# Two norms at the end of a transformer block from one pass of column sums, and narrower weight splits

## The diff under test

The squares of the last product stage are made one block late on ScalarE. VectorE makes, beside each chunk of `x`, the square weighted with (final weight squared + EPS), so that one accumulation over 512 columns gives the sums for the final norm and for the norm after it. The context's squares are made and summed earlier, beside the second feed-forward part, and its inverse root is taken ahead. Layer 0's norm multiplies by the final weight times its own scale; the final-normed `x` itself is written after that. Apart from this, the high and low halves are made only of the rows and columns that products read (half of an attention-branch block, three quarters of a block of the last feed-forward part, 32 columns of the time-step block, 48 of the low-rank gate block), and the time-step products move 32 columns instead of 256.

```diff
+def used(what):
+    rows = {"attn_branch": 4, ("ffn_out", 2): FC - 2 * KC}.get(what, KC)
+    cols = SSM_HEADS if what == "dt" else G1W if isinstance(what, tuple) and what[0] == "gla_g1" else UC
+    return slice(0, rows), slice(0, cols)
+def square_of(b, c):
+    return b.part[(0, 1, 3)[c % 3]][:]
...
 # TensorE
-                        last = three(out[:, a * UC:(a + 1) * UC], [h[:, k0 + k, o:o + P] for h in x],
-                                     [w[s][:, k, :] for w in (b.whi, b.wlo)], k == 0, k == kc - 1)
+                        last = three(out[:, a * UC:a * UC + width], [h[:, k0 + k, o:o + P] for h in x],
+                                     [w[s][:, k, 0:width] for w in (b.whi, b.wlo)], k == 0, k == kc - 1)
...
-    norm_sum(S)
+        if p == 1:
+            pe.wait_ge(R.sems["ctx_summed"], KC - 1)
+            mm(bank[6][:, 0:S], ones, b.part[2][:, S:T2], start=True, stop=True).then_inc(*R.made("ctx_sum_ready"))
+    def both_sums(within):
+        pe.wait_ge(*R.next("stat_read"))
+        g["norms"] += 1
+        pe.wait_ge(R.sems["both_summed"], KC - 3)
+        mm(bank[4][:, :], ones, b.part[2][:], start=True, stop=False)
+        within()
+        for c in (KC - 2, KC - 1):
+            pe.wait_ge(R.sems["final_square"], c + 1)
+            pe.wait_ge(R.sems["weighted_square"], c + 1)
+            last = mm(bank[4][:, :], ones, square_of(b, c), start=False, stop=(c == KC - 1))
+        last.then_inc(*R.made("sum_ready"))
...
         if i == 0 and which == 0:
-            keep_on(3, bank[7])
-            column_sums(t)
-            block()
+            both_sums(block)
...
 # ScalarE
-        nc.scalar.copy(b.whi[u % SPL][:], b.raw[pos % RAW][:]).then_inc(*R.made("hi_ready"))
+        rows, cols = used(ring[pos][0])
+        nc.scalar.copy(b.whi[u % SPL][:, rows, cols], b.raw[pos % RAW][:, rows, cols]).then_inc(*R.made("hi_ready"))
...
+    def squares_of(k):
+        for c in range(2 * k, 2 * k + 2):
+            R.n["evac"] += 1
+            act.wait_ge(R.sems["chunk_taken"], R.value("evac"))
+            if c >= 3:
+                act.wait_ge(R.sems["both_summed"], max(1, c - 3))
+            fn(square_of(b, c)[:, 0:S], b.x[:, c, 0:S], ACT.Square).then_inc(*R.made("final_square"))
+    def final_squares(k):
+        if k:
+            squares_of(k - 1)
+        if k == 3:
+            tables()
+            act.wait_ge(R.sems["ctx_sum_ready"], 1)
+            inverse(b.rstd[:, S:T2], bank[6][:, 0:S], eps)
+            squares_of(3)
...
-        stage(4, taken_squares(S) if n == 6 else None)
-    tables()
-    rstd(S, D, ahead=False)
+            if p == 1:
+                ctx_square(k)
+        stage(4, final_squares if p == 2 else None)
+    split()
+    act.wait_ge(*R.next("sum_ready"))
+    inverse(b.rstd[:, 0:S], bank[4][:, S:T2], eps_squared).then_inc(*R.made("rstd_ready"))
+    inverse(b.sg[0][:, 0:S], bank[4][:, 0:S], eps, "stat_read").then_inc(*R.made("final_inverse"))
...
 # GpSimd: the context's squares beside the second part, then both kinds of squares
+    for c in range(1, KC - 2):
+        pool.wait_ge(R.sems["final_square"], c + 1)
+        pool.wait_ge(R.sems["weighted_square"], c + 1)
+        if c > 1:
+            pool.wait_ge(*R.own("both_summed"))
+        tt(b.part[2][:], square_of(b, c), square_of(b, 0) if c == 1 else b.part[2][:], ALU.add)             .then_inc(*R.made("both_summed"))
...
 # VectorE
-        ttn(b.wlo[u % SPL][:], b.raw[blocks[u] % RAW][:], b.whi[u % SPL][:], ALU.subtract).then_inc(*R.made("lo_ready"))
+        rows, cols = used(ring[blocks[u]][0])
+        ttn(b.wlo[u % SPL][:, rows, cols], b.raw[blocks[u] % RAW][:, rows, cols], b.whi[u % SPL][:, rows, cols],
+            ALU.subtract).then_inc(*R.made("lo_ready"))
...
-        stage(4, add_to_x)
-    norm1("final", b.x)
-    dve.wait_ge(*R.own("norm_input"))
+    def add_and_square(k):
+        for c in range(2 * k, 2 * k + 2):
+            chunk()
+            o = b.x[:, c, 0:S]
+            ttn(o, bank_of(c % 2)[:, 0:S], o, ALU.add).then_inc(*R.made("chunk_taken"))
+            if c >= 3:
+                dve.wait_ge(R.sems["both_summed"], max(1, c - 3))
+            dve.wait_ge(*R.own("chunk_taken"))
+            stt(square_of(b, c)[:, S:T2], o, weights_squared[:, c:c + 1], o, ALU.mult, ALU.mult) \
+                .then_inc(*R.made("weighted_square"))
+    stage(4, add_and_square)
...
+        if i == 0 and which == 0:
+            dve.wait_ge(R.sems["final_inverse"], 1)
+            for c in range(KC):
+                stt(b.x[:, c, 0:S], b.x[:, c, 0:S], vec("final", c), b.sg[0][:, 0:S], ALU.mult, ALU.mult) \
+                    .then_inc(*R.made("norm_input"))
+            dve.wait_ge(*R.own("norm_input"))
         if ahead:
             take_rows(bank[5])
```

More of the change, by code:

```diff
@@ L174 @@
 SEMS = (["raw_loaded%d" % i for i in range(RAW)] + [
-    "first_loaded", "params_loaded", "tables_loaded", "x_loaded", "ctx_loaded", "first_summed", "rel_table", "rel_stored", "rel_loaded0", "rel_loaded1", "wg2_loaded",
+    "ctx_square", "ctx_summed", "ctx_sum_ready", "final_square", "weighted_square", "both_summed", "final_inverse", "first_loaded", "params_loaded", "tables_loaded", "x_loaded", "ctx_loaded", "first_summed", "rel_table", "rel_stored", "rel_loaded0", "rel_loaded1", "wg2_loaded",
     "rope_loaded", "keys_swapped", "result_ready", "stored",
@@ L308, in mod_last @@
     return m in (17, MODU - 1)
+G1W = 48
+def used(what):
+    rows = {"attn_branch": 4, ("ffn_out", 2): FC - 2 * KC}.get(what, KC)
+    cols = SSM_HEADS if what == "dt" else G1W if isinstance(what, tuple) and what[0] == "gla_g1" else UC
+    return slice(0, rows), slice(0, cols)
 def is_mod(what):
@@ L608, in three, with unit @@
         return mm(out, wl, xh, start=False, stop=last)
-    def unit(x, t, kc=KC, k0=0, tokens_out=False, fresh=False, single=False,
-             between=None):
+    def unit(x, t, kc=KC, k0=0, tokens_out=False, fresh=False, width=UC, between=None):
         s = g["unit"] % SPL
         pe.wait_ge(*R.next("lo_ready"))
-        for c in range(1 if single else 2):
-            both = 2 if single else 1
+        for c in range(2):
             if g["chunks"] >= 4:
-                pe.wait_ge(*R.next("chunk_taken", both))
+                pe.wait_ge(*R.next("chunk_taken"))
             out = bank[2 * s + c]
@@ L631, in unit @@
                     for k in range(kc):
-                        last = three(out[:, a * UC:(a + 1) * UC], [h[:, k0 + k, o:o + P] for h in x],
-                                     [w[s][:, k, :] for w in (b.whi, b.wlo)], k == 0, k == kc - 1)
-            last.then_inc(*R.made("chunk_ready", both))
-            g["chunks"] += both
+                        last = three(out[:, a * UC:a * UC + width], [h[:, k0 + k, o:o + P] for h in x],
+                                     [w[s][:, k, 0:width] for w in (b.whi, b.wlo)], k == 0, k == kc - 1)
+            last.then_inc(*R.made("chunk_ready"))
+            g["chunks"] += 1
             if between and c == 0:
@@ L646, in first_units @@
         first = g["unit"]
-        w = lambda n, k, c: [h[(first + n) % SPL][:, k, c * P:(c + 1) * P] for h in (b.whi, b.wlo)]
-        out = lambda n, c: bank[2 * ((first + n) % SPL) + c][:, 0:tokens[n]]
+        wide = lambda n: G1W if single and not n else P
+        w = lambda n, k, c: [h[(first + n) % SPL][:, k, c * P:c * P + wide(n)] for h in (b.whi, b.wlo)]
+        out = lambda n, c: bank[2 * ((first + n) % SPL) + c][0:wide(n), 0:tokens[n]]
         for n, c in columns:
@@ L761, in stage @@
                 group_turn()
[L763 to L770, removed]
     def keep_on(n, out):
@@ L909, in products @@
     stage(12, b.xn1, S)
-    stage(1, b.xn1, S, tokens_out=True)
+    stage(1, b.xn1, S, tokens_out=True, width=SSM_HEADS)
     pe.wait_ge(R.sems["chunk_taken"], 2 * at["gates"])
@@ L1417, in splits_and_functions @@
     tables()
-    act.wait_ge(R.sems["dve_step"], 1)
+    act.wait_ge(R.sems["dve_step"], 2)
     act.wait_ge(R.sems["x_loaded"], 16)
@@ L1587, in splits_and_functions, with ctx_square, inverse @@
         part(b.xn1[0][:, c, :], width=S)
-    for n in (8, 8, 6):
+    def ctx_square(c):
+        if c == 0:
+            act.wait_ge(R.sems["ctx_loaded"], 16)
+        if c >= 2:
+            act.wait_ge(R.sems["ctx_summed"], max(1, c - 2))
+        fn(b.part[c % 2][:, S:T2], b.x[:, c, S:T2], ACT.Square).then_inc(*R.made("ctx_square"))
+    def inverse(dst, src, bias, taken="act_step"):
+        fn(dst, src, ACT.Ln, bias=bias, scale=1.0 / D).then_inc(*R.made(taken))
+        act.wait_ge(*R.own(taken))
+        return fn(dst, dst, ACT.Exp, scale=-0.5)
+    eps, eps_squared = b.small[:, 63:64], b.small[:, 61:62]
+    def squares_of(k):
[13 more added lines that the diff above has]
+            squares_of(3)
+    for p, n in enumerate((8, 8, 6)):
         def ffn(k):
@@ L1816, in splits_and_functions @@
         t = S if i == LAYERS - 1 else T2
[L1817 to L1828, removed]
+        if i:
             rstd(T2, D)
```

(39 more changed lines are left out.)

## The program it belongs to

```python
def rmsnorm(x, w):
    y = x * rsqrt(mean(x * x, axis=-1) + EPS)
    return y * w

# end of first_block
h = h + swiglu(rmsnorm(h, norm2_w), w_ffn_in, w_ffn_out)
h = rmsnorm(h, final_norm_w)                 # the 256 tokens of the first block
# layer 0 of the second part: both streams
h_lat = rms_norm(h, g_mix) * (1 + scale_lat) + shift_lat
h_ctx = rms_norm(ctx, g_mix) * (1 + scale_ctx) + shift_ctx
```

## Baseline

| | |
|---|---|
| median of 3 runs | 3007.13 us (3003.31 to 3016.26) |
| profiled execution | 3007.09 us, span 3004.9 us |
| TensorE busy | 2878.8 us, 96% |
| VectorE busy | 1848.3 us, 62% |
| ScalarE busy | 1142.7 us, 38% |
| GpSimd busy | 304.9 us, 10% |
| chain that ended last | PE 85%, DVE 9%, ACT 4%, issue 2% |
| mean granted TensorE clock | 0.986 |

### Its profile

How to read it: one execution, slowest core, us unless ns; L and a number is a source line. 1 busy time by engine, 2 the same in 40 slices (tenths; PEclk the granted TensorE clock), 3 DMA queues, 4 the chain that set the end, 5 groups by cost and what they waited for, 6 DMA issues and landing times.

```text
span 3004.9 us, 43406 instructions
## 1 busy us (share of the span) xinstructions
PE 2878.8 (96%) x18438; PEld 2343.4 (78%) x18438; DVE 1848.3 (62%) x2660; ACT 1142.7 (38%) x1603; POOL 304.9 (10%) x284
## 2 busy tenths in 40 slices
PE   8998888998999999999999999999999999998999
PEld 7888888997864787887657888777778888784899
DVE  4477766555456466764775677647656775546554
ACT  3245564445234332223344222334432223425443
POOL 1000001101000111112002111100111011000110
PEclk9999999999999999999999999999999999998999
DMA  8936324454210244432213444321034443211353
GB/s 294 333 128 247 127 82 171 167 185 169 92 50 29 98 182 150 184 143 99 71 43 122 158 179 172 136 106 50 29 132 162 180 170 112 100 71 43 141 183 127
DMA packets 59617, 407.01 MB, mean 135 GB/s; under 512 B 6520, under 2 KB 9848, under 8 KB 11168
## 3 DMA queue, kind: packets, MB, share of 16 engines
q1 hardware_dynamic: 58224, 400.00, 36.5%
q0 software_dynamic: 1200, 4.23, 0.5%
HBM read 402.60 MB, written 1.09 MB: 134 GB/s over the span
## 4 chain that ended last, share of the span: by engine, by line
PE 85%; DVE 9%; ACT 4%; issue 2%; POOL 0%; DMA 0%; DVEq 0%; ACTq 0%
PE bank L606 25%; PE bank L608 24%; PE bank L607 24%; DVE wlo L1981 3%; ACT whi L1351 2%; PE bank L1095 1%; DVE part L2403 1%; PE bank L1145 1%; PE bank L1089 1%; PE bank L1257 1%; PE bank L1239 1%; PE bank L1223 1%; PE bank L706 1%; PE bank L1099 1%; DVE xnlo L2395 1%
## 5 line engine op out<-in xcount | busy, mean ns | idle before, releaser
L1981 DVE TENSOR_TENSOR wlo<-raw,whi 128x2048 fp32r<-128x2048 f32 x281 | 647.4, 2304 | 453.6 <-ACT whi L1351 453.6
L1351 ACT CAST whi<-raw 128x2048 fp32r<-128x2048 f32 x281 | 535.3, 1905 | 623.1 <-PE bank L608 618.2
L606 PE MATMUL bank<-xnhi,whi 128*128 128x512 f32 (+1 forms) x1760 | 663.6, 377 | 39.2 <-DVE xnlo L2395 18.9
L608 PE MATMUL bank<-xnhi,wlo 128*128 128x512 f32 (+1 forms) x1760 | 648.5, 368 | 0.0
L607 PE MATMUL bank<-xnlo,whi 128*128 128x512 f32 (+1 forms) x1760 | 646.8, 367 | 0.0
L606 PEld LDWEIGHTS bank<-xnhi,whi 128*128 128x128 f32 x1760 | 335.3, 191 | 138.0 <-issue 59.9
L608 PEld LDWEIGHTS bank<-xnhi,wlo 128*128 128x128 f32 x1760 | 335.4, 191 | 57.2
L607 PEld LDWEIGHTS bank<-xnlo,whi 128*128 128x128 f32 x1760 | 335.8, 191 | 53.6 <-issue 0.2
L606 PE MATMUL bank<-hidhi,whi 128*128 128x512 f32 (+1 forms) x1024 | 373.3, 365 | 0.0
L607 PE MATMUL bank<-hidlo,whi 128*128 128x512 f32 (+1 forms) x1024 | 372.1, 363 | 0.0
L608 PE MATMUL bank<-hidhi,wlo 128*128 128x512 f32 (+1 forms) x1024 | 371.7, 363 | 0.0
(11 more groups left out here) (327 smaller groups left out, 4024.4 us busy)
## 6 DMA issues: line engine op xcount, KB each, us to landing
raw<-in_wall SPq DMA_DIRECT2D x317, 1024.0 KB, 4.8
vraw<-in_wall SPq DMA_DIRECT2D x60, 1024.0 KB, 4.8
x<-in_x SPq DMA_DIRECT2D x2, 1024.0 KB, 6.7
bias<-relative_offsets POOLq DMA_DIRECT2D x2, 768.0 KB, 6.1
x<-relative_offsets POOLq DMA_DIRECT2D x2, 768.0 KB, 8.6
out<-x SPq DMA_DIRECT2D x1, 1024.0 KB, 4.8
vec<-in_vec SPq DMA_DIRECT2D x1, 665.0 KB, 10.1
aqk<-aqk POOLq DMA_DIRECT2D x2, 256.0 KB, 3.3
```

What stands on the lines that cost most here:

```text
L606: mm(out, wh, xh, start=first, stop=False)
L608: return mm(out, wl, xh, start=False, stop=last)
L1351: nc.scalar.copy(b.whi[u % SPL][:], b.raw[pos % RAW][:]).then_inc(*R.made("hi_ready"))
L1981: ttn(b.wlo[u % SPL][:], b.raw[blocks[u] % RAW][:], b.whi[u % SPL][:], ALU.subtract).then_inc(*R.made("lo_ready"))
```

## Timing with the edit

New time over old: 0.9979, so close to no change.

The changed kernel takes 3004.78 us (median of 20 runs, 2998.88 to 3009.64) against 3011.38 us for the kernel before, measured in the same sessions (20 runs). The ratio is 0.9979, with a 95% interval of 0.9970 to 0.9988: 6.6 us faster, where 14.3 us were forecast, and outside the range of 2986 to 3001 us. The forecast of 2993 us started from 3007.13 us; against the 3011.38 us measured here, 4.3 us of the distance to it belong to the kernel before and not to the change.

The account below looks back on a forecast made before the run. TensorE, busy 96% of the span, was taken as the bound. Terms -14.5 + 3.3 - 2.5 - 1.0 + 0.4 = -14.3 us gave 2993 us, 2986 to 3001 in eight cases of ten.

Parts of the forecast that it names:

- The norm starts 14.5 us earlier: End of the first block: the next norm's first multiplication was put at 722.3 instead of 736.78, so 14.5 us earlier.
- the waits for the low half: Last product stage: three waits of TensorE for the low half of the weights, 0.8 us each, were to go.
- The moved multiplications give back 3.3 us: Eight final-norm multiplications, now ahead of a copy TensorE already waits 1.8 us for, were to cost 3.3 us there.
- the way to a slower kernel: Longer wait and slower GpSimd additions hold TensorE at lower clock through the following mixer: about 3023 us; slower, chance 0.04.
- Half a split saves 2.5 us in the attention branch: Attention-branch blocks: halving their split was to remove 2.5 us of waiting for the low half.
- 32 columns save 1 us: Time-step products: 32 columns were to save perhaps 1 us, an estimate, as weight loads then set their pace.
- The context's added sum costs 0.4 us: The added context sum was to cost 0.4 us.

## Afterwards

### Why the gain was less than half of the forecast

The kernel became 6.6 us faster, not 14.3 us. It is faster because the end of the first block is shorter: in the profiled executions the norm behind it starts 12.9 us earlier, counted from the last product stage's first block, 5.2 us of them by the narrower halves alone. The largest loss is that the eight multiplications that write the final-normed `x` were put ahead of a copy that TensorE waits for: with nothing else moved than these, behind that copy, the ratio to the kernel before goes from 0.9979 (0.9970 to 0.9988) to 0.9959 (0.9942 to 0.9975), 6 us, of which the forecast held 3.3 us. The two intervals touch, but the same move in the changed kernel with 256-column time steps took the ratio from 0.9975 to 0.9958, and the stretch from the first to the second block behind the norm went to 17.6 us both times, from 22.5 and from 23.6 us.

No single term makes up the 7.7 us that are missing. By the stages of the profiled executions the earlier norm is 1.6 us short of the forecast, the multiplications cost 1.6 us more, the attention branch gives 1.0 us less, and the 32-column products cost 2.4 us where they were to save 1.0 us. The last of these was smaller in other executions (1.3 us) and is not clear of the noise in the timed runs.

The narrower halves alone, in the kernel before, give a ratio of 0.9982 (0.9968 to 0.9995), 5.4 us. The one pass for two norms, placed as it was, adds little to that: the changed kernel with 256-column time steps stands at 0.9975 (0.9963 to 0.9986), 2 us further and not clear of the intervals. With the multiplications behind the copy as well it stands at 0.9958 (0.9944 to 0.9972), about 7 us further than the halves alone, though the intervals touch; the traces agree: from the last product stage to the second block behind the norm it takes 47.0 us instead of 54.7 us.

- **The norm starts 14.5 us earlier.** Nearly right: 12.9 us. Of it, 5.2 us come with the narrower halves alone; the rest is the final norm and the eight column sums that no longer stand in a row. Of the missing 1.6 us, 1.1 us lie behind the last product. From there to the norm's first multiplication the forecast had 4.6 us, for three column sums, a modulation block and ScalarE; it took 5.7 us, and 0.7 us of them TensorE waited for GpSimd, a wait that the forecast did not have. GpSimd's last four additions of 512 columns follow one another with 0.2 us between them and took 2.55, 1.31, 1.29 and 1.39 us; the first had started 0.35 us after a VectorE subtraction of 1.76 us. That the wait would go without this collision is likely, but no run shows it. The collision has the other order too: a subtraction of 384 columns took 1.67 us beside an addition that had started 0.03 us before it, and 0.56 us in the kernel with narrower halves alone, where the addition ahead of it had just ended and the next, 0.13 us behind it, took 1.03 us instead of 0.75 us; but this subtraction is not on the chain that released the norm. The Trainium skill, on the page "SBUF — State Buffer", section "SBUF: two separate sides", says that a VectorE operation with two SBUF inputs and a GpSimd operation that reads SBUF lock a shared pair of ports against each other, and that the later one waits for the whole of the earlier; the trace agrees to within 0.2 us, as the 1.26 us left of the addition and 0.56 us make 1.82 us, against 1.67 us. A further part of the 1.6 us is that the waits for the low half, put at 0.8 us each, had been 0.6 to 0.7 us.
- **The moved multiplications give back 3.3 us.** The place was right, the size was not. The wait did grow by 3.3 us: it is 3.7 us in the changed kernel and 0.4 us with the multiplications behind the copy, where in both TensorE ran in part at half clock ahead of it; without that it was 5.1 us with 256-column time steps, and 1.8 us in the kernel before. But behind the longer wait TensorE ran at 1.2 GHz: its products followed by 0.42 us instead of 0.23 us for over 3 us. From the mixer's first block to its second that makes 22.5 us against 17.6 us, 4.9 us in all. The forecast named the lower clock behind this wait as the way to a slower kernel, at full cost through the mixer, and left it out of the sum; it belonged in the sum, at 1.6 us. The timed difference of 6 us is 1 us more than these 4.9 us, which is within its interval.
- **Half a split saves 2.5 us in the attention branch.** Somewhat too much: the 2.5 us of waiting for the low half went to nothing, but the stage and the blocks behind it are only 1.5 us shorter (2.0 us with the narrower halves alone). The blocks of the next stage are still split in full, and TensorE now waits 1.56 us for the low half of the first of them, where it did not wait before.
- **32 columns save 1 us.** Wrong in sign. Products of 32 columns came every 0.112 us, those of 256 columns every 0.113 us: the weight loads, of 128 columns in either, are what had not changed, and the forecast itself said that they would set the pace of the new products without asking it of the old. The Trainium skill says on the page "TensorE: Matmul & The Clock Gate", section "Back-to-back issue gap", that in a stream of loads and products the spacing is set by both together; the trace agrees in that an eighth of the columns changed it by 0.001 us. Then the granted clock fell to half while TensorE streamed these short products, and they came every 0.214 us, as did the 256-column products behind them. The stretch took 1.3 to 2.4 us longer in each of the three profiled executions with 32 columns, and the same 41.0 us to within 0.1 us in each of the four with 256. In timed runs that is at most a trace: 1.0005 (0.9994 to 1.0016) for the 32 columns alone in the kernel before, and 0.9975 instead of 0.9979 when the changed kernel goes back to 256.
- **The context's added sum costs 0.4 us.** Right, by the traces: the stretch ahead of the last product stage, in which it lies, took 78.7 us in the kernel with the same halves and no such sum, and 79.2 to 79.3 us in each of the four kernels that have it.
- **The rest.** Stages that changed alike in the executions come to about -1.5 us in the branch, -8.1 us at the block's end and up to 2.4 us more at the time steps, some -7 us, close to the measured -6.6 us. That the changed kernel's profiled execution was 2.9 us longer all the same comes from three other places: 4.8 us in the state-space steps behind the time steps, with stretches at half clock, 3.9 us behind the mixer's second block, and 1.3 us ahead of the attention branch. That this is the change's doing is not shown. In the state-space steps the three executions with 32 columns lost 3.1 to 4.8 us, but of those with 256 columns one lost 4.7 us as well, one 2.1 us, and the one with narrower halves alone nothing. Why one execution falls to the lower clock there and another does not stays open.

### What to carry to other kernels

Work that is taken off one path has to be put where nothing waits for what comes after it: look up what stands next on that engine and who waits for it, and put the moved work behind it: here that was worth 6 us. Before making a product's moving side shorter, compare its spacing with that of the weight loads; here a product of 32 columns came every 0.112 us and one of 256 columns every 0.113 us, so the shorter one gained nothing, and the clock fell while it ran. And when single executions spread by more than the change, compare the stages that come out alike in all of them, and be slow to blame the change for a low clock in one.

### What the runs showed of the hardware

- TensorE's clock can fall with no gap recorded between its products: from 320 to 345 us, over the time-step products of 32 columns, TensorE was recorded busy 24.6 of 25 us and the granted clock was 0.80, against 1.00 at 22.9 us with 256 columns.
- VectorE and GpSimd slow each other: a subtraction of 384 columns took 1.67 us behind an addition that had just started, instead of 0.56 us, and an addition on GpSimd 2.55 us instead of 1.3 us where it stood behind a subtraction of 1.76 us.
- One execution's trace can mislead by several us where the clock is concerned: the state-space stretch took 266.9 to 271.7 us over seven executions, each of another kernel, and two kernels with the same work there and 256 columns stood at 266.9 and 271.6 us.
